# Attention units: small matmuls in one group, forget rows over 128 rows, two output-projection tiles inside the unit loop

### What does this kernel compute?

```python
xn = rmsnorm(h, norm_mix[layer])
mn = rmsnorm(mem, norm_mem[layer])
# layer 0: causal attention, the scores get c[query] - c[key], c = cumsum(log_sigmoid(forget))
# layer 1: rotary q and k, three dilated branches joined by their log-sum-exp
# both: 12 such heads of 64 channels over 512 tokens, and 4 heads over 256 memory tokens
heads = jnp.concatenate([mix, mem_out], axis=1)
h = h + merge_heads(heads) @ w_out[layer]          # 1024 x 1024
h = h + conv_ffn(rmsnorm(h, norm_ffn[layer]), ...)
```

### What does the change do?

In the unit loop, TensorE now issues for step u the scores of unit u+1, the transposes of unit u-1 and the output of unit u-2, one after another, and then all steps of the beside work; before, these were the scores of u+1, one step, the transposes of u, the other steps, the output of u-1. ScalarE's and VectorE's loops follow. In layer 0 the two matmuls that add the forget rows take all 128 rows, with a selection matrix that is zero in the other head's half, in place of 64 rows each. Two tiles of the output projection join the beside work: they take the pairs in the order in which they are finished, six pairs of each in steps of two, then the seventh pair and the last pair of both. The rest of the output projection has six tiles.

```diff
 def steps_of(u):
-    return 3 if u % 3 == 0 else 2
+    return 3 if u % 4 == 0 and u < 24 else 2
+OUTPUT_STEPS = {28: 1, 29: 1, 30: 1, 31: 1, 32: 1, 33: 0}
...
-        parts_r = sb("parts_r", [P, P], F32R)
+        parts_r = sb("parts_r", [P, 2, P], F32R)
...
-                    if u >= QB + 1 and (u - 1) % QB == 0:
-                        pair_high(PAIRS[(u - 1) // QB - 1])
                     if u + 1 < len(UNITS):
                         exponents(u + 1)
+                    if u >= QB + 1 and (u - 1) % QB == 0:
+                        pair_high(PAIRS[(u - 2) // QB])
...
-                    if u < len(UNITS):
-                        kept(u)
+                    if 1 <= u <= len(UNITS):
+                        kept(u - 1)
...
+                def first_outputs():
+                    slots = [open_piece()]
+                    banks = [bank_of(t[0]), bank_of(t[0] + 1)]
+                    def block(i, order):
+                        pe.wait_ge(S("heads"), pairs + order + 1)
+                        pair = PAIRS[order]
+                        for j, (w, a) in enumerate(((w_hi, g_hi), (w_hi, g_lo), (w_lo, g_hi))):
+                            mm = pe.matmul(ps[banks[i]], w[:, slots[i], P * pair:P * pair + P], a[:, pair, :],
+                                           start=(order == 0 and j == 0), stop=(order == len(PAIRS) - 1 and j == 2))
+                            if j == 0 and (i, order) in ((0, 0), (1, len(PAIRS) - 1)):
+                                mm.then_inc(S("w_used"), 1)
+                        return mm
+                    for i in range(2):
+                        if i:
+                            slots.append(open_piece())
+                        pe.wait_ge(S(freed[banks[i]][0]), freed[banks[i]][1])
+                        for order in range(6):
+                            block(i, order)
+                            if order % 2:
+                                yield
+                    for i in range(2):
+                        block(i, 6)
+                    yield
+                    for i in range(2):
+                        block(i, 7).then_inc(S("tile"), 1)
+                        freed[banks[i]] = ("x_done", n.next("x_done"))
+                    t[0] += 2
...
-                            pe.matmul(ps[2 + g][:, 0:width], parts_r[half(g), :], forget_rows[half(g), pair, 0:width], start=False, stop=False)
+                            pe.matmul(ps[2 + g][:, 0:width], parts_r[:, g, :], forget_rows[:, pair, 0:width], start=False, stop=False)
...
-                for u in range(len(UNITS) + 1):
+                for u in range(len(UNITS) + 2):
                     if u + 1 < len(UNITS):
                         scores(u + 1)
-                    next(steps, None)
+                    if 1 <= u <= len(UNITS):
+                        turned(u - 1)
+                    if u >= 2:
+                        output(u - 2)
                     for name, at in zip(BESIDE_PIECES, DONE_AT):
                         if u == at + 2 and name in TURNED[layer]:
                             turn(name, layer)
-                    if u < len(UNITS):
-                        turned(u)
-                        for _ in range(steps_of(u) - 1):
-                            next(steps, None)
-                    if u:
-                        output(u - 1)
+                    for _ in range(OUTPUT_STEPS[u] if u in OUTPUT_STEPS else steps_of(u)):
+                        next(steps, None)
+                for _ in steps:
+                    pass
...
-                pe.wait_ge(S("heads"), (NP + NMP) * (layer + 1))
-                project(8, "x_done", operand=g)
+                project(6, "x_done", operand=g)
```

More of the change, by code:

```diff
@@ L159, in bank_of @@
         for first in first_beside:
-            if first <= tile < first + len(BESIDE_PIECES):
+            if first <= tile < first + len(BESIDE_PIECES) + 2:
                 return (tile - first) % 2
@@ L879, in vector_layer @@
                     if u >= QB + 1 and (u - 1) % QB == 0:
-                        pair_low(PAIRS[(u - 1) // QB - 1])
+                        pair_low(PAIRS[(u - 2) // QB])
                     beside(u)
@@ L1633, in beside @@
                         ready[name] = n.value["dve_freed"]
+                    yield from first_outputs()
+                def first_outputs():
[25 more added lines that the diff above has]
+                    t[0] += 2
                 def wait_for(name):
@@ L2022, in constants @@
     caus = (np.arange(P)[:, None] <= np.arange(P)[None, :]).astype(np.float32)
-    part_rows = np.zeros((P, P), np.float32)
+    part_rows = np.zeros((P, 2, P), np.float32)
     for g in range(2):
-        part_rows[64 * g:64 * g + 3] = 1
+        part_rows[64 * g:64 * g + 3, g] = 1
     return dict(con=con, eye=eye, part_rows=part_rows, mask_fox=np.ascontiguousarray(fox[:P, :P].astype(np.float32)), mask_dil=by_block(dil), rope=rope, caus=caus, s5_zeros=np.zeros(((Q - 1) * 16, 256), np.float32))
```

### What did one profiled run look like?

How to read it: one execution, slowest core, us unless ns; L and a number is a source line. 1 busy time by engine, 2 the same in 40 slices (tenths; PEclk the granted TensorE clock), 3 DMA queues, 4 the chain that set the end, 5 groups by cost and what they waited for, 6 DMA issues and landing times.

```text
span 2352.4 us, 27414 instructions
## 1 busy us (share of the span) xinstructions
PE 2155.0 (92%) x10808; PEld 1715.3 (73%) x10808; DVE 1301.4 (55%) x1822; ACT 456.1 (19%) x834; POOL 860.6 (37%) x1016
## 2 busy tenths in 40 slices
PE   5889798998799999979989999998899989999995
PEld 5668586776588888767768878787666668788774
DVE  7775655437653244674444736546636747637274
ACT  2112301210100000313342201112223422102021
POOL 3323223232244444432214444444332224444442
PEclk8899899997899999989999999999999989999997
DMA  7977577576799998875529989898864448899895
GB/s 256 226 145 168 113 149 143 124 180 180 209 241 193 195 193 195 180 149 111 108 55 208 193 176 195 178 192 183 179 130 103 90 105 190 174 194 194 182 194 119
DMA packets 121351, 393.60 MB, mean 167 GB/s; under 512 B 25172, under 2 KB 27348, under 8 KB 120712
## 3 DMA queue, kind: packets, MB, share of 16 engines
q0 software_dynamic: 96624, 350.46, 70.3%
q1 hardware_dynamic: 24600, 41.39, 5.5%
HBM read 387.92 MB, written 3.92 MB: 167 GB/s over the span
## 4 chain that ended last, share of the span: by engine, by line
PE 46%; DVE 6%; DMA 2%; ACT 1%; issue 1%; POOL 0%; DVEq 0%; ACTq 0%
PE ps L1559 39%; PE ps L1656 2%; PE ps L1685 2%; DMA w_lo<-in_w 2%; PE ps L1671 1%; DVE arena L899 1%; DVE g_lo L455 1%; DMA w_hi<-in_w 1%; DVE small L848 1%; ACT arena L1487 0%; DVE arena L794 0%; PE ps L1662 0%; DVE arena L900 0%; PE ps L1622 0%; DVE g_hi L454 0%
## 5 line engine op out<-in xcount | busy, mean ns | idle before, releaser
L1559 PE MATMUL ps<-h_hi,w_hi 128*128 128x512 f32 x1760 | 712.9, 405 | 27.6 <-DVE h_lo L501 15.8
L1559 PE MATMUL ps<-h_lo,w_hi 128*128 128x512 f32 x1760 | 691.5, 393 | 0.0
L1559 PE MATMUL ps<-h_hi,w_lo 128*128 128x512 f32 x1760 | 691.0, 393 | 0.0
L413 POOL DMA_DIRECT2D w_hi<-in_w x334 | 185.4, 555 | 1297.3 <-PE ps L1559 1284.7
L1559 PEld LDWEIGHTS ps<-h_hi,w_hi 128*128 128x128 f32 x1760 | 333.5, 189 | 126.0 <-issue 30.1
L1559 PE MATMUL ps<-g_hi,w_hi 128*128 128x512 f32 (+1 forms) x880 | 349.9, 398 | 39.8 <-DVE g_lo L455 28.1
L1559 PEld LDWEIGHTS ps<-h_hi,w_lo 128*128 128x128 f32 x1760 | 333.6, 190 | 71.9
L1559 PEld LDWEIGHTS ps<-h_lo,w_hi 128*128 128x128 f32 x1760 | 334.2, 190 | 65.2 <-issue 2.2
L418 POOL TENSOR_SCALAR w_lo<-w_hi 128x1024 fp32r<-128x1024 f32 x334 | 362.0, 1084 | 40.9 <-DMA w_hi<-in_w 35.0
L1559 PE MATMUL ps<-g_lo,w_hi 128*128 128x512 f32 (+1 forms) x880 | 342.6, 389 | 0.0
L1559 PE MATMUL ps<-g_hi,w_lo 128*128 128x512 f32 (+1 forms) x880 | 342.2, 389 | 0.0
(11 more groups left out here) (363 smaller groups left out, 1950.6 us busy)
## 6 DMA issues: line engine op xcount, KB each, us to landing
w_hi<-in_w POOLq DMA_DIRECT2D x334, 512.0 KB, 4.0
w_lo<-in_w POOLq DMA_DIRECT2D x334, 512.0 KB, 5.8
arena<-in_ada SPq DMA_DIRECT2D x40, 512.0 KB, 6.9
x<-in_ada SPq DMA_DIRECT2D x8, 512.0 KB, 7.0
x<-in_xT SPq DMA_DIRECT2D x1, 2048.0 KB, 9.0
x<-in_xT SPq DMA_DIRECT2D x4, 512.0 KB, 5.3
arena<-in_memT SPq DMA_DIRECT2D x2, 1024.0 KB, 6.9
out_y<-arena SPq DMA_DIRECT2D x1, 2048.0 KB, 6.3
```

What stands on the lines that cost most here:

```text
L413: pool.dma_start(w_hi[:, q % SLOTS, :], A["w"][q]).then_inc(S(f"high_in{q % SLOTS}"), 16)
L1559: mm = pe.matmul(bank, w[:, slot, cols], a(k), start=(k == 0 and i == 0), stop=(k == blocks - 1 and i == 2))
```

### What were the times without the change?

| | |
|---|---|
| time, median of 3 (lowest, highest) | 2356.21 us (2351.83, 2357.52) |
| the profiled execution: time, span | 2354.17 us, 2352.4 us |
| TensorE busy (PE) | 2155.0 us, 92% |
| VectorE, ScalarE, GpSimd busy | 1301.4, 456.1, 860.6 us |
| mean granted TensorE clock | 0.955 |
| projection matmuls (L1559) on the chain of waits | 39% of the span |
| score matmuls (L1656): first and last start | 1055.6 and 1893.9 us |

### Faster or slower?

New time over old: 1.0054, so slower.

The changed kernel takes 2366.35 us (median of 4 runs, 2362.00 to 2369.74) against 2354.20 us for the kernel before in the same comparison: a ratio of 1.0054, with a 95% interval of 1.0031 to 1.0076. It is about 12 us slower.

What follows compares the result with a forecast made beforehand. TensorE was taken to bound the kernel where the change acts; -7 and -10 (output tiles), -3 (grouping), +3 (forget rows) and +5 (weight wait) gave -12 us, so 2344 us, with a range of 2333 to 2354.

Steps and rivals of the forecast that it cites:

- the 3 us that grouping was to save: Both layers' attention stages: fewer changeovers, though small kinds still follow each other, and an easier start save 3 us together.
- never idle in the middle of both layers: Middle of both attention stages: TensorE always has work and runs dry only at their ends, once 60 beside steps are used.
- the softmax chain: Ends of the attention stages: the unit's softmax chain ends TensorE's waits, 1.79 us for scores and 2.72 us for transposes.
- Output tiles in the unit loop: Ends of the attention stages: up to 42 matmuls per layer moved there gain 7 us in layer 0, 10 in layer 1.
- Weight slots held until the last unit: Second tile behind the output tiles: its low half comes late, and the wait gives back 2.5 us per layer, 5 in all.
- Forget rows over 128 rows: Layer 0's forget matmuls: two heads no longer share the array's halves, at most 0.23 us each, 3 us lost in 24 units.
- The rival path that was named: Weight transfers give back 7 us per layer, not 2.5, and layer 1's clock does not recover: 2357 us; no separate chance.

### Why was the prediction wrong?

The prediction was 2344 us, 12 us faster; the kernel became 12 us slower (0.54%, between 0.31 and 0.76%).

**The main cause is the new order of a unit's work: the transposes follow the scores at once, while the ScalarE copy that they wait for is still queued behind a later unit's exponentials.** ScalarE executes its program in order, as the trace shows: in the middle of layer 1 it stood idle for some 2.7 us with the copy's input ready, since the exponentials ahead of it waited for VectorE. The Trainium skill says so of these queues ("PSUM — Partial Sum Buffer", section "Engine vs sequencer instructions": those of ScalarE, VectorE and GpSimd are strict FIFO), and this trace agrees, by the 2.7 us of idleness beside a ready copy. In the old order a projection step of six matmuls stood between scores and transposes and covered the copy. With the copy moved ahead of the exponentials in the changed kernel, and nothing else touched, the transposes' waits fell from 7.8 to 1.2 us and the slowdown from 0.54% to 0.11% (interval -0.03 to 0.24%). In the trace that is 8.3 of the 10.0 us lost in the attention stages (for each layer, from its first score matmul to the feed-forward part). Covering the copy by putting one projection step back between scores and transposes took the transposes' waits to 1.3 us as well, but that kernel stayed 0.48% slower than before: scores and projection matmuls took longer in their turn.

**The step that failed: the 3 us that grouping was to save, by fewer changeovers and an easier start.** It has the wrong sign. The new order alone, with the old forget rows and all output tiles at the end, took 8 us more than the kernel before (ratio 1.0034, 1.0022 to 1.0046). The prediction said that TensorE is never idle in the middle of both layers (in layer 1 it had one wait, of 1.73 us) and took it that no waits would arise there. It priced only TensorE's changeovers, and did not ask in which order ScalarE's loop would serve the new sequence. The kernel before showed the queue already: at the end of layer 0, where no projection steps are left, its transposes waited 2.72 us for this very copy, a wait that the prediction put down to the softmax chain.

**The changeovers save nothing either.** Transposes followed by outputs took 0.99 us for eight, and 0.79 us when a projection matmul followed. Grouping removed a changeover at one place and made one at another. Between the scores of units 9 and 25 in layer 0 the small matmuls took 1.8 us more with the new order alone, at a granted clock of 1.00 and without any wait; the transposes there took 10.2 us instead of 7.4, and still 10.2 with the copies moved. The Trainium skill ("TensorEngine Tiling (Array Packing)", section "Key Properties") says that a change of tiling mode drains TensorE. Transposes run as 128 x 128 and outputs as 128 x 64, and the 0.2 us between them agrees with it.

**Output tiles in the unit loop: 17 us of idle and slow time filled, 5 given back, 12 gained.** The direction was right: in the old order they gained 9 us (ratio 0.9962, 0.9947 to 0.9978), and the transposes' waits, 6.4 us at the ends of the layers, fell to 1.6. But this gain did not survive in the new order. The three parts of the change, each alone, add up to 0.3 us in the trace, and the change cost 10.0, so they are not additive. At the end of layer 1, where the tiles should have filled the waits, the transposes of the changed kernel waited 3.79 us at once for a copy behind the last exponentials, and 1.22 us with the copies moved ahead. The time from unit 25's scores to the feed-forward part of layer 1 then fell from 87.36 to 83.77 us.

**Weight slots held until the last unit: 2.5 us a layer for the late low half of a weight piece.** The mechanism was right, the size off in layer 0: the wait was 4.33 us there and 2.04 us in layer 1. Layer 0 pays a second time. In the 10 us after its wait the mean granted clock was 0.71, between the levels of 1.2 and 2.4 GHz, and TensorE ran 32 matmuls; in the next 10 us, at 1.00, it ran 46. At 0.227 us each the 14 missing ones are an estimated 3 us more. That is not what made the kernel slower, since the faster kernel with the output tiles alone has the same wait (4.31 us). Loading the low half earlier in the changed kernel shortened the two stages by only 2.2 us.

**Forget rows over 128 rows: 3 us lost.** About right: alone they cost 2.6 us in the trace and 0.12% (-0.01 to 0.26%) in time. At 512 keys scores and forget rows took 1.63 us instead of 1.30, and the matmuls for the causal mask behind them gave back 0.1 us, so that such a unit lost 0.23 us, the most that the prediction gave it.

**The rival path that was named** (weight transfers giving back 7 us a layer and no recovery of layer 1's clock, 2357 us; its terms add up to 2358) is not what happened. In layer 0 the wait and the slow stretch behind it do come to some 7 us, but the output tiles alone had them too and gained; in layer 1 the wait was 2.04 us, and between 1880 and 1900 us, where the kernel before had a granted clock of 0.67, it was 1.00.

**What stays open.** With the copies moved, the kernel is 1.7 us behind the kernel before in the trace, but 10.5 us behind the one with the output tiles alone in the old order. Of these 10.5 us the forget rows measured 2.6 alone, the dearer changeovers 1.8 in 16 units of layer 0, and TensorE waits 5.08 us in the middle of layer 1 instead of 1.73, mostly in scores whose exponentials wait for VectorE. The rest is not taken apart, and no run separates the order from the new division of the projection steps and the deeper pipeline that came with it.

### What carries over to other kernels?

Before one engine's work is reordered, write down beside it the program order of every engine that serves it: a copy queued behind an operation with a long input chain is as late as that operation, however early its own input is. A step that looks like an interruption may be what hides such a queue, and a profile that shows no wait there says only that it is hidden; look where such steps have run out, for there the queue may show. When several changes are made together, measure each alone: here a filler that gained 9 us by itself and an order that cost 8 came out as 12 us lost.

### What did the runs show of the hardware that was not expected?

- Two float32r matmuls on 64 rows each, directly behind score matmuls on 64 rows, start while these still stream: at 512 keys 0.56 us after the first of the scores, which take 1.13 us in the profile. On 128 rows they start 1.06 us after it.
- A sequence of transposes grew by 0.2 us when outputs in 64-column form followed it rather than matmuls over the whole array, almost independent of its length: two transposes took 0.13 and 0.33 us, eight 0.79 and 0.99 us.
- One wait of 4.33 us cost an estimated 3 us more after its end: 32 matmuls in 10 us at a mean granted clock of 0.71, against 46 in the next 10 us at 1.00.
